# A hybrid decoder layer on eight cores: x and B of five slots are turned by VectorE and moved inside SBUF

### What does this kernel compute?

```python
xbc_act = silu(causal_dwconv(xbc_ext, w['ssd_conv_w'], w['ssd_conv_b']))
xs, bm, cm = split(xbc_act, [SSD_WIDTH, SSD_WIDTH + SSD_GROUPS * SSD_STATE])   # 256 | 256 | 256
...
X = (xs * dt[..., None]) in chunks of 128 tokens
cb = einsum('nctgk,ncsgk->nctsg', C, B)
y_diag = einsum('nctsg,nctsgr,ncsgrp->nctgrp', cb, decay, X)
chunk_states = einsum('nctgk,nctgr,nctgrp->ncgrpk', B, to_end, X)
h_last, h_in = lax.scan(carry_state, h0, (chunk_states, chunk_decay))
y_off = einsum('nctgk,ncgrpk,nctgr->nctgrp', C, h_in, exp(acs))
```

### Which lines change?

Slots 3 to 7 (`MOVED` to the last) are no longer transposed by TensorE. After the new tokens' values VectorE transposes `xbT` in squares of 32 x 32 into `xb_quads`. Sixteen transfers inside SBUF, four at each of the groups va 0, c 0, c 1 and va 1 in SyncE's list, carry the squares to their partitions in `xb_tok`. Each waits for the last value slot, since `xb_tok` lies over the weight splits of the values. VectorE's products and ScalarE's copies of B then read `xb_tok` in two parts each. The SiLU of the last xBC block moves from c 0 to after the second value slot's evacuation. Slots 0 to 2 and the sample tokens are handled as before.

```diff
+MOVED = 3
+def moved(j):
+    return MOVED <= j < NSLOT
...
-            elif kind == "xb":
+            elif kind == "xb" and not moved(s[1]):
                 jobs += [("xt", s[1]), ("bt", s[1])]
...
+    xb_quads = sb(r2t, "xb_quads", [P, NSLOT - MOVED, 4, P])
...
+    r3t = ExitStack()
+    xb_tok = sb(r3t, "xb_tok", [P, NSLOT - MOVED, 2, NW * P])
...
+    def x_of(j, b):
+        pairs = xb_tok[:, j - MOVED, :, 0:2 * P].rearrange("p h (q n) -> p h q n", q=2)
+        return pairs[:, :, :, b * QUAD:(b + 1) * QUAD]
...
+            if GI["va", 0] <= g < GI["va", 0] + 4:
+
+                prj_filled(sp, ("v", NSLOT - 1))
+                sp.wait_ge(sem("x_turned"), 4)
+                for i in range(4):
+                    q, at = (i + g - GI["va", 0]) % 4, i % 2 * P
+                    sp.dma_start(xb_tok[q * QUAD:(q + 1) * QUAD, :, i // 2, at:at + P],
+                                 xb_quads[i * QUAD:(i + 1) * QUAD, :, q, :]).then_inc(sem("moved"), 16)
...
         def turn_xb(j):
 
+            if moved(j):
+                return
...
         def add_state(j, at, first, last_one, s):
 
-            aux_drained(pe, ("bt", j))
+            if moved(j):
+                pe.wait_ge(sem("x_acted"), 4 + 2 * (j + 1 - MOVED))
+            else:
+                aux_drained(pe, ("bt", j))
...
         def far_state(j):
-            aux_drained(pe, ("xt", j))
+            if moved(j):
+                pe.wait_ge(sem("x_turned"), 4 + 2 * (j + 1 - MOVED))
+            else:
+                aux_drained(pe, ("xt", j))
...
                 sig(sc.activation(fd[0][:, n, :], prj(job)[:, 256:VW], ACT.Copy, scale=scale), prj_free(job))
+                if n == 1:
+                    xbc_silu(3)
...
         def b_tokens(j):
+            if j >= 2:
+                act_e.wait_ge(sem("ssd_st"), j - 1)
+            if moved(j):
+                act_e.wait_ge(sem("moved"), 16 * 17)
+                for g in range(2):
+                    dst = b_tok[j % 2][:, g * P:(g + 1) * P].rearrange("p (h q c) -> p h q c", h=2, q=2)
+                    sig(sc.activation(dst, x_of(j, 2 + g), ACT.Copy), "x_acted")
+                return
...
             elif kind[0] == "c":
-                if kind[1] == 0:
-                    xbc_silu(3)
                 c_block(kind[1])
...
+            dve.wait_ge(sem("moved"), 16 * 17)
+            for b in range(2):
+                hs = slice(2 * b, 2 * b + 2)
+                out = dst[:, hs, :].rearrange("p h (q c) -> p h q c", c=QUAD)
+                sig(v.tensor_tensor(out, x_of(j, b), w[:, hs].unsqueeze(2).unsqueeze(3).to_broadcast([P, 2, 2, QUAD]), ALU.mult),
+                    "x_turned")
+
+        def turn_quads():
+
+            for b in range(4):
+                dve.wait_ge(sem("x_acted"), b + 1)
+                src = xbT[:, b, MOVED * P:SEQ].rearrange("p (n c) -> p n c", c=QUAD)
+                dst = xb_quads[:, :, :, b * QUAD:(b + 1) * QUAD].rearrange("p j q c -> p (j q) c")
+                sig(v.transpose(dst, src), "x_turned")
...
             elif kind[0] == "v":
                 new_values()
+                turn_quads()
```

More of the change, by code:

```diff
@@ L364, in decoder_layer @@
     r2b.close()
+    r2t = ExitStack()
+    for n in range(2):
+        sb(r2t, f"ext_kept_also{n}", [P, XW + CV])
+    sb(r2t, "xbT_kept", [P, 4, XW])
+    xb_quads = sb(r2t, "xb_quads", [P, NSLOT - MOVED, 4, P])
+    r2t.close()
     r2c = ExitStack()
@@ L387, in decoder_layer @@
     r3a.close()
+    r3t = ExitStack()
+    xb_tok = sb(r3t, "xb_tok", [P, NSLOT - MOVED, 2, NW * P])
+    r3t.close()
     r3b = ExitStack()
@@ L614, in _ @@
                 sp.wait_ge(sem("r_done"), NCH)
-                sp.dma_start(r_slots, r_row[0:1, NQ:F].rearrange("o (n t) -> o n t", n=NSLOT)).then_inc(sem("r_in_slots"), 16)
+                sp.dma_start(r_slots, r_row[0:1, NQ:F].rearrange("o (n t) -> o n t", n=NSLOT)).then_inc(sem("moved"), 16)
             if kind == ("z", 0):
@@ L783, in token_scales @@
             pe.wait_ge(sem("ld_cst"), 16)
-            pe.wait_ge(sem("r_in_slots"), 16)
+            pe.wait_ge(sem("moved"), 16)
             aux_open(pe, ("rcol",))
@@ L1331, in b_tokens @@
         def b_tokens(j):
+            if j >= 2:
[6 more added lines that the diff above has]
+                return
             job, r = ("bt", j), P if j < NSLOT else NQ
             aux_filled(act_e, job)
-            if j >= 2:
-                act_e.wait_ge(sem("ssd_st"), j - 1)
             sig(sc.activation(b_tok[j % 2][0:r, :], aux(job)[0:r, 0:256], ACT.Copy), aux_free(job))
@@ L1354, in scores @@
                 aux_filled(act_e, ("tp", h - 2, 1))
+            else:
+                act_e.wait_ge(sem("ssd_st"), NSLOT)
             for half in range(2):
@@ L1619, in new_values @@
             aux_filled(dve, job)
-            dve.wait_ge(sem("fd_zeroed"), 1)
+            dve.wait_ge(sem("zeroed"), 4)
             x, f = V[0:NQ, NSLOT + NPG, :], fd[0][0:NQ, NSLOT, :]
@@ L1760, in x_tokens @@
                 run(v.tensor_tensor(w_far[:, :, :], fd[3][:, 0:FAR, 0:NH], eD[:, 0:FAR, :], ALU.mult))
-            aux_filled(dve, job)
-            src = aux(job)[0:r, 0:256].rearrange("p (h d) -> p h d", h=NH)
             w = w_far[:, j, :] if j < FAR else fd[3][0:r, j, 0:NH]
@@ L1766, in x_tokens @@
             dst = xw[j % 2][:, :, :] if j < FAR else xdt[0:r, j - FAR]
-            sig(v.tensor_tensor(dst, src, w.unsqueeze(2).to_broadcast([r, NH, HD]), ALU.mult), aux_free(job))
+            if not moved(j):
+                aux_filled(dve, job)
+                src = aux(job)[0:r, 0:256].rearrange("p (h d) -> p h d", h=NH)
+                sig(v.tensor_tensor(dst, src, w.unsqueeze(2).to_broadcast([r, NH, HD]), ALU.mult), aux_free(job))
+                return
+            dve.wait_ge(sem("moved"), 16 * 17)
[10 more added lines that the diff above has]
+                sig(v.transpose(dst, src), "x_turned")
         def decayed_cb(j):
@@ L2168, in small_outputs @@
             gp.wait_ge(sem("k_scaled"), 4)
-            gp.wait_ge(sem("small_zeroed"), 1)
+            gp.wait_ge(sem("zeroed"), 5)
             state = small[:, SMO["pool"]].rearrange("p (b n c) -> p b n c", b=2, n=2)
@@ L2188, in near_xw @@
                 return
-            aux_drained(gp, ("xt", j))
+            if j < NSLOT:
+                gp.wait_ge(sem("x_turned"), 4 + 2 * (j + 1 - MOVED))
+            else:
+                aux_drained(gp, ("xt", j))
             gp.wait_ge(sem("eD_done"), 2)
@@ L2252, in zero_keys @@
                 gp.wait_ge(sem("small_out"), 6)
+                gp.wait_ge(sem("moved"), 16 * 17)
             else:
@@ L2265, in _ @@
             sig(g_.memset(x[:, :, :], 0.0), "zeroed")
-        sig(g_.memset(fd[0][:, NSLOT, :], 0.0), "fd_zeroed")
-        sig(g_.memset(small[:, :], 0.0), "small_zeroed")
-        gp.wait_ge(sem("small_zeroed"), 1)
+        sig(g_.memset(fd[0][:, NSLOT, :], 0.0), "zeroed")
+        sig(g_.memset(small[:, :], 0.0), "zeroed")
+        gp.wait_ge(sem("zeroed"), 5)
         gp.wait_ge(sem("sq_halved"), 1)
```

### What does the profiler show before the change?

How to read it: one execution, slowest core, us unless ns; L and a number is a source line. 1 busy time by engine, 2 the same in 40 slices (tenths; PEclk the granted TensorE clock), 3 DMA queues, 4 the chain that set the end, 5 groups by cost and what they waited for, 6 DMA issues and landing times.

```text
span 378.4 us, 7832 instructions; the slowest of 8 cores (378.0 to 378.4 us)
## 1 busy us (share of the span) xinstructions
PE 372.1 (98%) x3098; PEld 364.1 (96%) x3098; DVE 195.7 (52%) x481; ACT 153.0 (40%) x326; POOL 60.7 (16%) x136
## 2 busy tenths in 40 slices
PE   8999999999999999999999999999999999999994
PEld 8999999999999999988998999999999999999994
DVE  2778899790062844557655124325666666620001
ACT  3775415442388043642654530244333333321111
POOL 1000012584033740110000026110000000000000
PEclk9999999999999999999999999999999999999998
DMA  7959511053159875557756589898989899898841
GB/s 183 312 130 274 192 57 57 16 153 70 58 165 280 232 231 164 179 158 201 245 179 198 136 260 285 285 291 262 298 296 288 271 288 287 299 294 278 291 173 57
DMA packets 25939, 79.16 MB, mean 209 GB/s; under 512 B 3908, under 2 KB 6992, under 8 KB 25776
## 3 DMA queue, kind: packets, MB, share of 16 engines
q1 hardware_dynamic: 25472, 77.88, 66.6%
q0 software_dynamic: 288, 0.53, 0.5%
q10 hardware_dynamic: 144, 0.26, 0.2%
HBM read 77.44 MB, written 1.22 MB: 208 GB/s over the span
## 4 chain that ended last, share of the span: by engine, by line
PE 98%; DVE 0%; ACT 0%; issue 0%
PE ps_pj L679 42%; PE ps_pj L1160 11%; PE ps_pj L661 5%; PE ps_pj L663 5%; PE ps_pj L662 5%; PE ps_y L667 4%; PE ps_pj L1070 4%; PE ps_pj L1058 4%; PE ps_aux L667 3%; PE ps_aux L884 1%; PE ps_st L667 1%; PE ps_aux L978 1%; PE ps_pj L717 1%; PE ps_pj L720 1%; PE ps_pj L724 1%; PE ps_aux L724 1%
## 5 line engine op out<-in xcount | busy, mean ns | idle before, releaser
L679 PE MATMUL ps_pj<-h_own,w_raw 128*128 128x134 f32 (+2 forms) x672 | 83.8, 279 | 0.0
L679 PEld LDWEIGHTS ps_pj<-h_own,w_raw 128*128 128x128 f32 x672 | 80.0, 189 | 1.7 <-issue 1.0
L679 PE MATMUL ps_pj<-h,w_raw 128*128 128x134 f32 x704 | 81.0, 277 | 0.0
L679 PEld LDWEIGHTS ps_pj<-h,w_raw 128*128 128x128 f32 x704 | 80.8, 189 | 0.0
L1414 ACT ACTIVATE cvt<-up,pv 128x134 f32<-128x134 f32 x44 | 21.9, 499 | 51.4 <-DVE up L1920 51.4
L1160 PE MATMUL ps_pj<-acts,w_raw 128*128 128x132 f32 x352 | 40.7, 276 | 0.0
L1160 PEld LDWEIGHTS ps_pj<-acts,w_raw 128*128 128x128 f32 x352 | 40.2, 190 | 0.0
L1923 DVE SCALAR_TENSOR_TENSOR cvt<-up,pv,cvt 128x134 f32<-128x134 f32 x44 | 15.8, 358 | 24.9 <-ACT cvt L1414 24.9
L661 PE MATMUL ps_pj<-h_hi,w_hi 128*128 128x344 f32 (+2 forms) x80 | 25.0, 313 | 0.0
L663 PE MATMUL ps_pj<-h_hi,w_lo 128*128 128x344 f32 (+2 forms) x80 | 24.9, 311 | 0.0
L662 PE MATMUL ps_pj<-h_lo,w_hi 128*128 128x344 f32 (+2 forms) x80 | 24.8, 311 | 0.0
(11 more groups left out here) (381 smaller groups left out, 654.9 us busy)
## 6 DMA issues: line engine op xcount, KB each, us to landing
w_raw<-in_wstream SPq DMA_DIRECT2D x128, 512.0 KB, 5.0
w_raw<-in_w_first SPq DMA_DIRECT2D x8, 256.0 KB, 6.9
x_odd<-in_xT SPq DMA_DIRECT2D x2, 688.0 KB, 9.0
x_g<-in_xT SPq DMA_DIRECT2D x2, 688.0 KB, 7.6
x_g<-in_xT SPq DMA_DIRECT2D x7, 172.0 KB, 6.2
w_raw<-in_w_v SPq DMA_DIRECT2D x1, 1056.0 KB, 12.0
cst<-in_cst SPq DMA_DIRECT2D x1, 540.0 KB, 10.3
x<-in_x_own SPq DMA_DIRECT2D x1, 536.0 KB, 7.2
```

The lines of the kernel that those rows point to most:

```text
L679: last = mm(dst, raw_of(g)[:, k, :], x[:, k, :], start=k == 0, stop=k == KD - 1)
```

### How long did it take before?

| quantity | value |
|---|---|
| median of 3 runs | 380.58 us (380.49 to 380.58) |
| profiled execution, its own time | 380.35 us |
| its span, slowest core | 378.4 us |
| TensorE busy | 372.1 us, 98% of the span |
| VectorE busy | 195.7 us, 52% |
| ScalarE busy | 153.0 us, 40% |
| GpSimd busy | 60.7 us, 16% |
| chain that ended last | TensorE 98%; of it the transposes of line 884 1% |
| read from HBM | 77.44 MB |

### What happened to the run time?

The edit cost 0.58% of the run time.

The changed kernel took 383.16 us (median of 9 runs, 381.84 to 383.99), the kernel before 380.68 us beside it. The ratio of the two is 1.0058, with a 95% interval of 1.0041 to 1.0076: slower by 0.6%, where 378.4 us was forecast. Ratios here leave out the few executions, of any kernel, in which the cores of one die show a lower granted clock and the time is longer, as in one of the kernel before that took 428.28 us at 0.85.

The account below looks back on a forecast made before the run. The prediction took TensorE alone to bound the kernel where the change acts, so removed work comes off one for one: 380.58 - 2.15 = 378.4 us, with the moves fitting the slack. Range 377.8 to 379.9 us.

Parts of the forecast that it names:

- The saving: TensorE's gate stage: twenty transposes fewer, 0.43 us of issue time for each of five slots, 2.15 us off the end.
- The work put on VectorE and ScalarE: VectorE's transposes in idle time at 90 to 100 us, ScalarE's last SiLU in gaps between value slots; no cost added.
- the cost of the transfers: Eight moves, 0.65 MB, queued between weight blocks at about 106 to 109 us: 2.3 us at 287 GB/s, estimated to fit.
- slack of 3.3 us: A weight block lands 5.9 us after issue and is needed five groups later, 9.2 us: 3.3 us spare.
- The forecast's rival: TensorE waits for u, pool, q weights: 512-byte pieces at quarter rate, eight moves 9.2 us, about 384.3 us; chance slower 0.10.

### Why was the prediction wrong?

The main cause: the moves inside SBUF occupy SyncE, which issues the weight loads too. Each of the sixteen takes it about 0.6 us (0.59 to 1.34), four in a row 2.6 to 3.4 us, where TensorE uses up a weight block in 1.84 us. The loads of the weight blocks pool 0, pool 1 and q 0, the first that TensorE then waited for, went out 4.6 to 7.7 us later than before, and TensorE waited 3.6 us for them on the slowest core. The changed kernel took 383.16 us, and 382.48 us with a fifth of the bytes in each move. With the sixteen moves left out it took 378.36 us, with all of them issued by GpSimd 378.62 us, and with all of them issued by SyncE, but spread over fourteen groups, 379.35 us. The kernel before took 380.7 to 381.3 us beside them.

**The saving was right.** The forecast took 2.15 us off for twenty transposes. The step from gate group to gate group shrank from 2.71 to 2.27 us, 2.2 us for five slots. The kernel without moves, 378.36 us, lands on the forecast sum of 378.4 us; in part by luck, since the kernel before took 381.0 us beside it and not 380.6 us, but the cores' spans shrank by 2.1 us, from 378.0 to 378.4 us down to 375.9 to 376.3 us.

**The work put on VectorE and ScalarE was judged rightly.** VectorE's four transposes took 3.00 us together from 86.29 us, where it then stood idle; ScalarE's SiLU took 1.07 us from 84.81 us, between two value slots. A product of half a slot takes 0.28 us and there are two, against 0.42 us from PSUM. Nothing waits for them on TensorE. The Trainium skill (VectorE: DVE Perf Modes, "The three transpose paths") says that VectorE transposes only within blocks of 32 x 32. The kernel is written to that limit, and no run here tries it: its transposes of 32 x 32 squares are followed by sixteen moves, and the price of this path lay there, not in the 3.00 us.

**The failed step is the cost of the transfers.** The forecast priced them by bytes: eight moves of 0.65 MB in the full stretch, 2.3 us at 287 GB/s, against a slack of 3.3 us. It gave no time to the issuing, which took 11.5 us of SyncE in all, and so it had the last moves issued at about 109 us, where the last issue ended at 115.5 us. With a fifth of the bytes the kernel still took 382.48 us, and an issue 590 ns in the median against 606 ns. The slack was measured from a load's issue, and it is of no use to a load that is issued 7.7 us late. That holds though the slack was larger than forecast: in the kernel before, pool 1's block was issued at 108.83 us on core 0 and first used at 120.64 us,

```profile
120.64 4.04 PE L679 MATMUL ps_pj<-h_own,w_raw 128*128 128x150 f32 x32
```

so that it had 11.8 us and not 9.2 us. Issued 7.7 us later it has 4.1 us, and a load takes 5.9 us in the median to land.

**The way in which it could end slower was named wrongly.** The forecast's rival was that pieces of 512 bytes run at a quarter of the rate, and it gave about 384.3 us. The measured 383.16 us is near that by luck, as the way was another. From 101.7 to 105.2 us nearly only moves ran on core 0 (the queue's packets, MB, and share of 16 engines):

```profile
q1 hardware_dynamic: 514, 0.24, 34.4%
```

0.24 MB in 3.5 x 16 x 0.344 = 19.3 us of one engine is 12.5 GB/s an engine. Weight loads reached 287 / 0.95 / 16 = 18.9 GB/s in the kernel before, so the moves ran at 0.66 of their rate, not 0.25. With the moves spread over the groups, the packets of 512 bytes took 28.7 ns on average from 110 to 120 us on core 5, which is 17.9 GB/s and as fast as the weight packets beside them. So the forecast's 2.3 us for eight moves would have been 3.3 us at 12.5 GB/s, not 9.2 us.

**Why a delay of 4.6 to 7.7 us costs up to 3.6 us, and not the same on every core.** In the run with a fifth of the bytes the slowest core's DMA share was 0.59 at 161 GB/s from 115 to 120 us; the late loads then went out in a bunch, five in 4.48 us, and took 9.7 us in the median to land where 5.3 us was usual. Delay in issuing is thus followed by queueing. All eight cores do this at about the same moment, and their waits in the changed kernel ranged from 0.2 to 3.6 us. The core that waited least issued pool 1's load first, at 114.85 us, and the one that waited most issued it last, at 116.57 us; the others lie between in both, though not in strict order. Why one core issues later or gets its bytes later than another was not tried.

The Trainium skill (DMA: Bandwidth & Descriptors, "Issuing engines are not separate DMA queues") says that issuing on several engines saves only the sequencer's time, which is usually small beside the transfer. By that rule the change of issuer would have brought little. The trace agrees that an issue is the smaller part, 0.57 us against 4.0 us in the median to landing for GpSimd's moves. The times go against it in this case: taking 11.5 us of issuing off SyncE, for 9.2 us on GpSimd, turned the ratio to the kernel before from 1.0058 into 0.9938. GpSimd's moves also went in larger packets, but leaving the issuer and the packets alone and only spreading the issues gave 0.994.

### What carries over to other kernels?

Price a transfer twice: its bytes on the DMA engines, and its issue on the engine that issues it. Where one engine feeds the weight stream, look at how long it is away between two loads, beside the time in which a block is used up (here 1.84 us). Away for 2.6 to 3.4 us four times running, SyncE starved TensorE; away for 0.6 us at most groups and for 1.4 to 1.8 us at two, it hardly did (one core waited, 0.5 us). What lies between was not tried. Spread over the groups the moves took the time from 383.16 to 379.35 us, on an engine with free time to 378.62 us. In the profile look at the issuing engine's timeline first when TensorE waits for a load: compare the times of issue before and after, then the time to landing.

### What did the runs show of the hardware?

- Issuing a move of 32 partitions inside SBUF took 590 ns in the median with 16 KB in 32 pieces and 606 ns with 80 KB in 160 pieces: within these sizes the number of transfers set the cost, not their bytes.
- The weight load issued behind four moves took 0.59 us of SyncE, where it takes 0.33 us otherwise.
- GpSimd issued the same moves in 573 ns each in the median, no slower than SyncE's 606 ns. Their bytes then went in packets of 4,096 and 1,024 bytes, where SyncE's went in packets of 512 bytes.
- Packets of 512 bytes inside SBUF took 28.7 ns on average among weight loads where the moves were spread (core 5, 110 to 120 us), and 39.2 ns where four were issued in a row (core 0, all sixteen moves). What slows them there was not tried.
- A DMA share of 1.04 over 10 us at 288 GB/s did not starve TensorE, where the loads were issued on time. Where they were issued late, the share was 0.59 over 5 us, and TensorE then waited 2.86 us for a block.
